# Three w_out quadrant sums added by GpSimd, other places for left operands and own blocks, and weighted x1 in split operands: a two-block kernel on eight cores

## The chip, the cores and the metric

The kernel runs as one launch on the eight cores of one Trainium2 chip. Every core runs the same program on its own inputs; there is no exchange between cores. The time of a run is in device microseconds (us), and it is that of the slowest core. Each core has five engines that run on their own and meet through semaphores: TensorE (PE in the profile), VectorE (DVE), ScalarE (ACT), GpSimd (POOL) and SyncE (SP, which here only issues DMAs). The 16 DMA engines of a core move the data that SP, ACT and POOL ask for.

## The reference

Two blocks follow one another on a sequence of 512 tokens of width 1024, in float32.

```python
h = rmsnorm(x, norm_g)
proj = h @ w_in                                  # qk, v, o, z_a, gates, u, z_b, qc, z_c
y_a = mlstm_branch(...) * silu(z_a)
y_b = pool_branch(...) * silu(z_b)
y_c = mem_attn_branch(...) * silu(z_c)
x1 = rmsnorm(x + concat([y_a, y_b, y_c]) @ w_out, final_norm_g)

p = x1 @ w_in_2 + b_in_2                         # a_u, a_v, q, k, v, r, a_low, g_a, g_b
y_a = spatial_gating(a_u, a_v, ...)
o = gla_chunked(q, k, v, log_f)                  # decayed linear attention over all past tokens
m = sigmoid(g_a) * y_a + sigmoid(g_b) * (norm(o) * silu(r))
h = layer_norm(alpha * x1 + m @ w_out_2)
out = layer_norm(alpha * h + square(relu(h @ w_ff1)) @ w_ff2)
```

## The kernel before

Each core computes the first block for the whole sequence up to its own 64 tokens (its input is shifted so that these come last), and the second block for its own 64 tokens alone. Up to about 343 us of the trace it is in the first block, behind that in the second.

**Split operands.** Where two arrays are multiplied in the first block, each is split into a rounded copy "hi" in float32r (an ACT copy) and the rest "lo" (a DVE subtraction, helper `lower`), and the helper `three` (lines 647 to 651) issues three float32r matmuls: hi by hi, hi by lo, lo by hi. A plain float32 matmul of the program stands in the trace as two instructions.

**w_out.** The product with w_out is done by 512x512 quadrants, in a scheme with fewer products, for which sums and differences of quadrants of y (left operands, `wo_left`) and of w_out (`WO_SUMS`: M5, M3, M6, M7, M4) are needed. M3 is a plain quadrant. The other four sums are made in two buffers `w_out_sums0` and `w_out_sums1` (`YOR`): SP loads a quadrant, and a DMA from POOL's queue with `accum_op=ALU.add` (`add_w_out`, line 2492) adds the next quadrant onto what lies there. M5, M6 and M4 follow one another in buffer 0, M3 and M7 in buffer 1, so each later sum waits until the one ahead of it in its buffer has been split. ACT and DVE split every sum (`wo_split`), every plain block (`split(WO)` to `split(WO + 3)`) and every left operand (`wo_left_hi`, `wo_left_lo`), in an order that is written out in the two functions `w_out_operands` (lines 1576 and 2218). PE runs eleven products of 24 matmuls in the order of `w_out_products`: M1, M2, block WO+2, M5, M2's second column with block WO+2, M3, M6, block WO+3 (first half), M7, block WO+3 (second half, with the first transposes of x1 in its middle), M4. `x1_squares`, `x1_scale` and `turn_row` turn the finished rows of x1, which first need the parts folded onto the residual.

**The own stream.** The weights of the second block come as 34 blocks of 2 MB (the last four have 1 MB), loaded by SP in their order (`load_own`) into a ring of 11 places. `place_of` gives each block its place; a block waits for the one that had its place before, and SP waits in order, so that a load that is held holds all behind it. Blocks 0 to 15 are for the stages ahead of the feed-forward (a_u is 2 and 3, r is 8 and 9, v2 is 10 and 11), 16 to 23 are ff1, 24 to 33 are ff2. Besides the places SP waits at three points: blocks from `EARLY_KEYS` on wait for the second key product, blocks from `LATE` (13) on for the last key product, and blocks from `LAST_PLACE` on (19 in the kernel before) for the end of `weighted_x1`.

**weighted_x1** (line 1190). The scores of the own 64 tokens of four heads against all tokens (`scores_t`, 128 x 4 x 256) multiply x1 (`residual`, 128 x 4 x 1024): 32 float32 matmuls of 256 columns (line 1199), then the sums of the scores (line 1203). The scores are finished by DVE's reduce at line 2367, which gives `own_scores`. Its result goes to `gla_values`, which multiplies it by v2 and adds a bias row times the sums of the scores.

**Bias rows.** POOL sets a part of `bias_rows_raw` to zero (line 2504, behind a wait for the first x1 square), then SP loads the bias rows.

## Time and profile before

| | us |
|---|---|
| three runs of the kernel | 532.71, 535.42, 572.92 |
| their median | 535.42 |
| the profiled execution, its own time | 531.1 |
| its span, slowest core (5) | 528.9 |
| spans of the eight cores | 524.0 to 528.9 |
| granted TensorE clock, mean of a core | 0.993 to 0.998 of full speed |
| PE busy in the span | 514.3 (97%) |
| DVE, ACT, POOL busy | 305.1, 223.3, 38.6 |

The span runs from the first to the last instruction of a core, and the execution's own time has 2.2 us more around it. Busy time is the time in which an engine has an instruction under way; matmuls are pipelined, so that one of 0.39 us can start every 0.23 us. All rows below are of core 5. A timeline row gives the start, the length, the engine, the line, the operation, what it writes from what it reads, the count, and in brackets how long the engine had been idle and what ended that.

### The profile page before, as it was taken

What the parts mean: (1) busy time and instruction counts of PE and PEld (TensorE: products, weight loads), DVE (VectorE), ACT (ScalarE), POOL (GpSimd) and SP (SyncE); (2) the same over time, 40 slices, a digit from 0 to 9 for tenths busy, and PEclk for the clock granted to TensorE, in tenths of its full rate; (3) what the DMA queues carried; (4) which work ended last, traced back from release to release, by engine and by line L of the source; (5) the groups of instructions that cost most, each with busy time, mean ns of one, the idle gap of its engine ahead of it and who ended that gap; (6) DMA issues with size and microseconds to landing.
All of it is one profiled execution on the core that took longest, in us unless ns stands there. A gap on an engine that the chain in (4) does not pass through costs nothing.

```text
span 528.9 us, 6784 instructions; the slowest of 8 cores (524.0 to 528.9 us)
## 1 busy us (share of the span) xinstructions
PE 514.3 (97%) x2749; PEld 383.0 (72%) x2749; DVE 305.1 (58%) x444; ACT 223.3 (42%) x298; POOL 38.6 (7%) x66
## 2 busy tenths in 40 slices
PE   8899999999999999999999999999999999999994
PEld 8788688888888888888888888883576774533331
DVE  2586869787878876677899867635336114300002
ACT  3686746667743316735356345438223002010100
POOL 0023100000000010000000102100000300200000
PEclk9999999999999999999999999999999999999998
DMA  8956797452222222220299776999989999999991
GB/s 189 356 206 220 193 321 185 99 194 79 81 80 81 79 81 56 106 92 11 78 281 186 136 246 200 320 328 355 348 297 321 327 333 311 300 359 340 342 344 66
DMA packets 13647, 112.77 MB, mean 213 GB/s; under 512 B 2092, under 2 KB 2924, under 8 KB 4528
## 3 DMA queue, kind: packets, MB, share of 16 engines
q1 hardware_dynamic: 11360, 101.28, 56.9%
q0 software_dynamic: 1888, 10.77, 10.1%
q8 instruction: 22, 0.36, 0.3%
q10 hardware_dynamic: 368, 0.28, 0.2%
q14 instruction: 9, 0.07, 0.1%
HBM read 112.06 MB, written 0.27 MB: 212 GB/s over the span
## 4 chain that ended last, share of the span: by engine, by line
PE 85%; DMA 10%; DVE 3%; ACT 1%; issue 1%; SPq 0%; POOLq 0%; DVEq 0%; POOL 0%
PE bank L649 19%; PE bank L651 19%; PE bank L650 19%; PE bank L1074 12%; DMA own_w<-in_w_own 6%; PE bank L1199 3%; DMA mem_k_w_and_mem_t<-in_first 3%; PE bank L1160 3%; PE bank L744 2%; PE bank L862 2%; DMA w_vo_sums<-in_vo_quadrants 1%; PE bank L1227 1%; DVE x_t_raw L1806 1%; PE bank L1109 1%; DVE qk L1908 1%
## 5 line engine op out<-in xcount | busy, mean ns | idle before, releaser
L649 PE MATMUL bank<-act_t_hi,w_hi 128*128 128x512 f32 x224 | 88.2, 394 | 1.3 <-DVE w_lo L1752 1.3
L651 PE MATMUL bank<-act_t_hi,w_lo 128*128 128x512 f32 x224 | 87.3, 390 | 0.0
L650 PE MATMUL bank<-act_t_lo,w_hi 128*128 128x512 f32 x224 | 87.2, 389 | 0.0
L1752 DVE TENSOR_TENSOR w_lo<-w_raw,w_hi 128x2048 fp32r<-128x2048 f32 (+1 forms) x22 | 43.8, 1998 | 23.9 <-ACT w_hi L1321 21.6
L649 PEld LDWEIGHTS bank<-act_t_hi,w_hi 128*128 128x128 f32 x224 | 42.1, 188 | 10.1 <-DVE w_lo L1752 1.7
L651 PEld LDWEIGHTS bank<-act_t_hi,w_lo 128*128 128x128 f32 x224 | 42.0, 188 | 8.9
L650 PEld LDWEIGHTS bank<-act_t_lo,w_hi 128*128 128x128 f32 x224 | 42.1, 188 | 8.4
L2416 DVE BATCH_NORM_STATS2 bn<-bank 128x6 f32<-128x512 f32 x2 | 1.4, 698 | 65.7 <-PE bank L1074 65.7
L1321 ACT ACTIVATE w_hi<-w_raw 128x2048 fp32r<-128x2048 f32 (+1 forms) x19 | 33.7, 1774 | 6.9 <-PE bank L651 6.9
L1074 PE MATMUL bank<-own_w,hidden_t 128*64 128x512 f32 x128 | 28.5, 595 | 1.7 <-DMA own_w<-in_w_own 1.7
L1074 PE MATMUL bank<-own_w,x_t_chunk 128*64 128x512 f32 x128 | 28.3, 595 | 0.0
L649 PE MATMUL bank<-w_hi,y_left_hi 128*128 128x512 f32 x72 | 28.2, 392 | 0.0
L1074 PE MATMUL bank<-own_w,h_t 128*64 128x512 f32 x128 | 28.1, 594 | 0.1
L651 PE MATMUL bank<-w_hi,y_left_lo 128*128 128x512 f32 x72 | 28.1, 390 | 0.0
L650 PE MATMUL bank<-w_lo,y_left_hi 128*128 128x512 f32 x72 | 28.0, 389 | 0.0
L1074 PEld LDWEIGHTS bank<-own_w,hidden_t 128*64 128x64 f32 x128 | 8.8, 137 | 20.0 <-issue 15.3
L1074 PEld LDWEIGHTS bank<-own_w,h_t 128*64 128x64 f32 x128 | 9.8, 137 | 16.3 <-issue 16.1
L1074 PEld LDWEIGHTS bank<-own_w,x_t_chunk 128*64 128x64 f32 x128 | 8.8, 137 | 17.0 <-issue 17.0
L1908 DVE SCALAR_TENSOR_TENSOR qk<-bank,vector_columns_sb,qk 128x511 f32<-128x511 f32 (+2 forms) x24 | 17.9, 747 | 4.2 <-ACT qk L1508 3.6
L1732 ACT ACTIVATE relu_rows<-bank 128x512 f32<-128x512 f32 x4 | 2.4, 597 | 39.2 <-PE bank L1074 39.2
L1529 ACT ACTIVATE y_left_hi<-y 128x1024 fp32r<-128x1024 f32 x9 | 9.4, 1055 | 22.1 <-PE bank L651 16.7
L649 PE MATMUL bank<-act_t_hi,k_w_hi 128*128 128x256 f32 x64 | 18.3, 285 | 0.0
(384 smaller groups left out, 1075.6 us busy)
## 6 DMA issues: line engine op xcount, KB each, us to landing
own_w<-in_w_own SPq DMA_DIRECT2D x30, 2048.0 KB, 16.7
w_raw<-in_w_blocks SPq DMA_DIRECT2D x19, 1024.0 KB, 5.4
w_vo_sums<-in_vo_quadrants POOLq DMA_DIRECT2D x4, 1024.0 KB, 8.7
w_out_sums<-in_wo_quadrants POOLq DMA_DIRECT2D x4, 1024.0 KB, 8.9
own_w<-in_w_own SPq DMA_DIRECT2D x4, 1024.0 KB, 32.0
w_vo_sums<-in_vo_quadrants SPq DMA_DIRECT2D x3, 1024.0 KB, 6.3
residual<-in_x SPq DMA_DIRECT2D x2, 1024.0 KB, 20.8
w_out_sums<-in_wo_quadrants SPq DMA_DIRECT2D x2, 1024.0 KB, 10.9
```

The lines of the kernel that those rows point to most:

```text
L649: pe.matmul(dst, lh, rh, start=start, stop=False, skip_group_check=onto)
L650: pe.matmul(dst, lh, rl, start=False, stop=False, skip_group_check=onto)
L651: return pe.matmul(dst, ll, rh, start=False, stop=stop, skip_group_check=onto)
L744: last = pe.transpose(dst[:, tile_of(i)], src(i), IDENT[:, :])
L862: last = pe.matmul(dst[:, c:c + P + 1], PP[h % 2][:, w:w + P], V[:, i, h, :], start=i == 0, stop=i == j)
L1074: last = pe.matmul(dst[half(e), :], x, w[:, kk, 512 * e:512 * e + 512], start=fresh and k == 0, stop=bool(end) and k == KC - 1)
L1160: last = pe.matmul(dst[i][:, :], X1O[:, k, :], w[:, kk, 512 * i:512 * i + 512], start=False, stop=k == KC - 1)
L1199: last = pe.matmul(dst[:, r], RES[:, j, tile_of(c)], PT[:, j, :], start=j == 0, stop=j == TT - 1)
L1321: act.activation(WH[slot_of(n)][:, c0:w], raw_of(n)[:, c0:w], ACT.Copy).then_inc(w_hi, 1)
L1529: act.activation(wo_left(x)[0][:, :, :], wo_left_of(x), ACT.Copy).then_inc(x_hi, 1)
L1752: return dve.tensor_tensor(dst, src, hi.bitcast(f32), ALU.subtract)
L1908: ins = dve.scalar_tensor_tensor(QK[:, c, back:S], b[:, 0:S - back], col(C_CW + 8 * (3 - back) + c), QK[:, c, back:S], ALU.mult, ALU.add)
```

## The change

Five things are changed.

1. The sums M6, M7 and M4 are no longer made by accumulating DMAs. SP loads the quadrant to be added plainly into one of two new buffers `w_out_quadrant0` and `w_out_quadrant1`, and POOL adds it with four TENSOR_TENSOR instructions of 128x512 each. M5 stays an accumulating DMA.
2. The new buffers lie where left operands lay; the left operands of slots 3 and 4 now lie where `act_t_lo` lay (from `TURNED + 16 K1` on), which the last product of the first block's inputs has left by then, and slots 1 and 2 have changed places.
3. `split(WO + 3)` stands ahead of M3's split on ACT and on DVE. The order in which own blocks 1, 2 and 3 are loaded, what they wait for, and `place_of` are changed.
4. POOL's zeros for the bias rows no longer wait for the first x1 square. The bias row of v is loaded once into one partition in place of four, without zeros ahead of it.
5. `weighted_x1` runs in split operands: ACT makes `x1_hi` and `scores_t_hi`, DVE makes `x1_lo` (in place of x1) and `scores_t_lo`, and PE runs 96 float32r matmuls in place of 32 float32 ones. The sums take eight float32r matmuls with one column of ones.

```diff
-    YLH, YLL = ([at(f"y_left{i}_{s}", [P, 4, 256], XS + 8 * K1 * i + o, f32r) for i in range(4)]
+    YLH, YLL = ([at(f"y_left{i}_{s}", [P, 4, 256], home + o, f32r)
+                 for i, home in enumerate((XS, XS + 16 * K1, XS + 8 * K1, TURNED + 16 * K1, TURNED + 24 * K1))]
                 for s, o in (("hi", 0), ("lo", 4 * K1)))
...
+    QUADRANT = [at(f"w_out_quadrant{i}", [P, 2048], XS + (24 - 8 * i) * K1) for i in range(2)]
...
+    X1H = at("x1_hi", [P, TT, D], TURNED + 16 * K1, f32r)
+    X1L = at("x1_lo", [P, TT, D], A, f32r)
...
-        WO_LEFT_SLOT = (0, 1, 2, 3, 0, 1, 2, 1, 2)
+        WO_LEFT_SLOT = (0, 1, 2, 3, 0, 4, 2, 4, 2)
...
         LATE = len(place_of)
-        place_of += [6, 7, 4, 9, 5, 0]
+        place_of += [6, 2, 9, 5, 4]
         LAST_PLACE = len(place_of)
...
-                pe.wait_ge(own_scores, 1)
-                for i in range(2): drained(pe, ("past", i))
+                pe.wait_ge(scores_lo, 1)
+                pe.wait_ge(x1_rows_lo, TT)
...
-                        last = pe.matmul(dst[:, r], RES[:, j, tile_of(c)], PT[:, j, :], start=j == 0, stop=j == TT - 1)
+                        last = three(dst[:, r], X1H[:, j, tile_of(c)], X1L[:, j, tile_of(c)], SCORES_H[:, j, :], SCORES_L[:, j, :],
+                                     j == 0, j == TT - 1)
...
-                    last = pe.matmul(dst[32 * j:32 * j + 32, 0:H * OWN], ONES[:, 0:32], PT[:, j, :], start=True, stop=True)
+                    pe.matmul(dst[0:1, 0:H * OWN], ONE[:, :], SCORES_H[:, j, :], start=j == 0, stop=False)
+                    last = pe.matmul(dst[0:1, 0:H * OWN], ONE[:, :], SCORES_L[:, j, :], start=False, stop=j == TT - 1)
...
                 wo_left_hi(4, M1)
+                split(WO + 3)
                 wo_split(M3, M2)
...
-                split(WO + 3)
...
+            act.wait_ge(x1_done, TT)
+            for j in range(TT):
+                act.activation(X1H[:, j, :], RES[:, j, :], ACT.Copy).then_inc(x1_rows_hi, 1)
...
+            act.wait_ge(own_scores, 1)
+            for i in range(2): drained(act, ("past", i))
+            act.activation(SCORES_H[:, :, :], PT[:, :, :], ACT.Copy).then_inc(scores_hi, 1)
...
+            def x1_rows_lower(j):
+
+                dve.wait_ge(x1_rows_hi, j + 1)
+                lower(X1L[:, j, :], RES[:, j, :], X1H[:, j, :]).then_inc(x1_rows_lo, 1)
+
+            for j in range(TT - 1): x1_rows_lower(j)
...
+            for i in range(2): drained(dve, ("past", i))
+            dve.wait_ge(scores_hi, 1)
+            lower(SCORES_L[:, :, :], PT[:, :, :], SCORES_H[:, :, :]).then_inc(scores_lo, 1)
+            x1_rows_lower(TT - 1)
...
+            def add_quadrant(i):
+
+                s = int(i == M7)
+                pool.wait_ge(quadrant_in[s], 16 * (1 + int(i == M4)))
+                for q in range(PARTS):
+                    c = slice(512 * q, 512 * q + 512)
+                    pool.tensor_tensor(YOR[s][:, c], YOR[s][:, c], QUADRANT[s][:, c], ALU.add).then_inc(quadrant_added, 1)
...
-            pool.wait_ge(vo_lo, wo_count(M5))
-            add_w_out(0, 1, 1)
-            pool.wait_ge(vo_lo, wo_count(M3))
-            add_w_out(1, 0, 1)
-            pool.wait_ge(vo_lo, wo_count(M6))
-            add_w_out(0, 1, 0)
+            for i, onto in zip(WO_ADDED, (M5, M3, M6)):
+                pool.wait_ge(vo_lo, wo_count(onto))
+                add_quadrant(i)
             pool.wait_ge(vo_lo, wo_count(M7))
+            pool.memset(BIAS_RAW[0:LO, :], 0.0).then_inc(zeros_set, 1)
             pool.wait_ge(squared, MT + TT + 1)
-            pool.memset(BIAS_RAW[0:LO, :], 0.0).then_inc(zeros_set, 1)
...
+            load_quadrant(0, 1, 1)
+            sp.wait_ge(*wo_done[M2])
+            load_quadrant(1, 0, 1)
+            sp.wait_ge(*wo_raw_of(M6)[1:])
+            load_quadrant(0, 1, 0)
             sp.wait_ge(w_lo, ENDS)
+            load_own(3)
+            sp.wait_ge(*wo_raw_of(M4)[1:])
             load_own(2)
```

**POOL's instructions, w_out to the first x1 square.** Before (w_out_sums0 and 1 are the two buffers of the sums; the names in brackets are the semaphores that an instruction waits for):

```order
L2488 DMA pool_w_sb_158<-in_pool_w 128x4x128 [waits mlstm_h_done]
L2492 DMA w_out_sums0_139<-in_wo_quadrants 128x2048 [waits w_quadrants0_loaded]
L2492 DMA w_out_sums0_139<-in_wo_quadrants 128x2048 [waits w_vo_lo]
L2492 DMA w_out_sums1_140<-in_wo_quadrants 128x2048 [waits w_vo_lo]
L2492 DMA w_out_sums0_139<-in_wo_quadrants 128x2048 [waits w_vo_lo]
L2504 MEMSET bias_rows_raw_198 32x512 [waits squares_summed,w_vo_lo]
L2459 TENSOR_SCALAR rstd_tmp_68<-mean_squares_66 128x1 [waits rstd_done,squares_summed]
L2460 TENSOR_TENSOR rstd_67<-rstd_tmp_68,minus_half_65 128x1 [waits pool_chain]
```

Now:

```order
L2522 DMA w_out_sums0_143<-in_wo_quadrants 128x2048 [waits w_quadrants0_loaded]
L2530 TENSOR_TENSOR w_out_sums0_143<-w_out_sums0_143,w_out_quadrant0_141 128x512 [waits w_out_quadrant0_in,w_vo_lo]
L2530 TENSOR_TENSOR w_out_sums0_143<-w_out_sums0_143,w_out_quadrant0_141 128x512 x3
L2530 TENSOR_TENSOR w_out_sums1_144<-w_out_sums1_144,w_out_quadrant1_142 128x512 [waits w_out_quadrant1_in,w_vo_lo]
L2530 TENSOR_TENSOR w_out_sums1_144<-w_out_sums1_144,w_out_quadrant1_142 128x512 x3
L2530 TENSOR_TENSOR w_out_sums0_143<-w_out_sums0_143,w_out_quadrant0_141 128x512 [waits w_out_quadrant0_in,w_vo_lo]
L2530 TENSOR_TENSOR w_out_sums0_143<-w_out_sums0_143,w_out_quadrant0_141 128x512 x3
L2538 MEMSET bias_rows_raw_206 32x512 [waits w_vo_lo]
L2489 TENSOR_SCALAR rstd_tmp_68<-mean_squares_66 128x1 [waits rstd_done,squares_summed]
```

Three DMAs issued by POOL have become twelve additions that it carries out itself, and the zeros stand behind them.

**SP's DMAs from the last block of w_out on.** w_raw0 is that block, own_w with a number is a place of the ring. Before:

```order
L2536 DMA w_raw0_49<-in_w_blocks 128x2048 [waits w_lo_done]
L2592 DMA final_g_all_152<-in_final_norm_g 128x1024
L2541 DMA own_w0_164<-in_w_own 128x4096 [waits w_lo_done]
L2598 DMA gate2_w_raw_208<-in_gla_w_gate2_2 16x512 x6
L2601 DMA bias_rows_raw_198<-in_bias_rows 16x512 [waits bias_rows_zeros_set]
L2601 DMA bias_rows_raw_198<-in_bias_rows 16x512
L2541 DMA own_w8_172<-in_w_own 128x4096 [waits x_lo_done]
L2541 DMA own_w1_165<-in_w_own 128x4096 [waits vo_first_product]
L2541 DMA own_w3_167<-in_w_own 128x4096 [waits bank_full7]
L2541 DMA own_w2_166<-in_w_own 128x4096 [waits bank_full1]
L2541 DMA own_w4_168<-in_w_own 128x4096
```

Now:

```order
L2624 DMA final_g_all_156<-in_final_norm_g 128x1024
L2629 DMA w_out_quadrant0_141<-in_wo_quadrants 128x2048
L2629 DMA w_out_quadrant1_142<-in_wo_quadrants 128x2048 [waits w_block_used]
L2629 DMA w_out_quadrant0_141<-in_wo_quadrants 128x2048 [waits w_out_quadrant_added]
L2573 DMA own_w0_168<-in_w_own 128x4096 [waits w_lo_done]
L2573 DMA own_w4_172<-in_w_own 128x4096 [waits w_out_quadrant_added]
L2641 DMA gate2_w_raw_216<-in_gla_w_gate2_2 16x512 x6
L2644 DMA bias_rows_raw_206<-in_bias_rows 16x512 [waits bias_rows_zeros_set]
L2644 DMA bias_rows_raw_206<-in_bias_rows 16x512
L2573 DMA own_w8_176<-in_w_own 128x4096 [waits x_lo_done]
L2573 DMA own_w1_169<-in_w_own 128x4096 [waits vo_first_product]
```

The first own block (place 0) now stands behind the third quadrant's load, and that load waits for M6's additions; the second one waits for M4's additions.

**DVE's instructions from v_hat to the score-weighted x1.** Before:

```order
L2354 TENSOR_SCALAR v_hat_196<-v_hat_196,mean_var_82,rstd_67 128x1024 [waits rstd_done,sg_v_var]
L2363 TENSOR_TENSOR level_scores_188<-bank0,level_masks_204 64x512 [waits own_tables_in,bank_full0,q_decayed,k_decayed]
L2363 TENSOR_TENSOR level_scores_188<-bank1,level_masks_204 64x512 [waits bank_full1]
L2363 TENSOR_TENSOR level_scores_188<-bank5,level_masks_204 64x512 [waits bank_full5]
L2363 TENSOR_TENSOR level_scores_188<-bank7,level_masks_204 64x256 [waits bank_full7]
L2367 TENSOR_REDUCE scores_t_195<-level_scores_188 64x256 [waits bank_free5,bank_free7,bank_free1,bank_free0]
L2372 TENSOR_TENSOR u_gelu_rows_211<-u_gelu_rows_211,gate_a_rows_212 128x512 [waits bank_free6,bank_free2]
L2375 COPY score_weighted_x1_t_215<-bank1 128x512 [waits bank_full1]
```

Now:

```order
L2373 TENSOR_SCALAR v_hat_204<-v_hat_204,mean_var_82,rstd_67 128x1024 [waits rstd_done,sg_v_var]
L1771 TENSOR_TENSOR x1_lo_189<-residual_120,x1_hi_188 128x1024 [waits x1_rows_hi] x3
L2389 TENSOR_TENSOR level_scores_196<-bank0,level_masks_212 64x512 [waits own_tables_in,bank_full0,q_decayed,k_decayed]
L2389 TENSOR_TENSOR level_scores_196<-bank1,level_masks_212 64x512 [waits bank_full1]
L2389 TENSOR_TENSOR level_scores_196<-bank5,level_masks_212 64x512 [waits bank_full5]
L2389 TENSOR_TENSOR level_scores_196<-bank7,level_masks_212 64x256 [waits bank_full7]
L2393 TENSOR_REDUCE scores_t_203<-level_scores_196 64x256 [waits bank_free5,bank_free7,bank_free1,bank_free0]
L1771 TENSOR_TENSOR scores_t_lo_191<-scores_t_203,scores_t_hi_190 128x1024 [waits scores_t_hi,bank_free3,bank_free2]
L1771 TENSOR_TENSOR x1_lo_189<-residual_120,x1_hi_188 128x1024 [waits x1_rows_hi]
L2402 TENSOR_TENSOR u_gelu_rows_219<-u_gelu_rows_219,gate_a_rows_220 128x512 [waits bank_free6,bank_free2]
L2405 COPY score_weighted_x1_t_223<-bank1 128x512 [waits bank_full1]
```

Three subtractions for x1 stand ahead of the level scores, and two more subtractions stand between the reduce that ends the scores and PE's product.

## Rows read from the trace of the kernel before

**Rows 1.** The page, the span in 40 slices: busy tenths of PE and DMA.

```profile
PE   8899999999999999999999999999999999999994
...
DMA  8956797452222222220299776999989999999991
```

**Rows 2.** The chain that ended last, 455 us to the end: start, us, what.

```profile
482.84 7.04 PE bank L1074 x32
...
489.90 30.18 DMA own_w<-in_w_own
...
520.12 1.96 PE bank L1074 x8
```

**Rows 3.** Waits of PE over the span: total us, times, longest us.

```profile
PE bank L1074 <- DMA own_w<-in_w_own: 1.7, 3, 0.7
```

**Rows 4.** Windows of 10 us: busy by engine, clock, DMA share, GB/s.

```profile
380.00:390.00 10.00, 10.00 (x83) 9.92 (x83) 3.90 (x15) 4.49 (x4) 1.02 (x2) 1.00 0.98 347
390.00:400.00 10.00, 10.00 (x56) 4.82 (x54) 6.67 (x9) 2.14 (x4) 0.00 (x0) 1.00 0.77 275
```

**Rows 5.** Timeline of PE, first matmul of w_out and first transpose of x1.

```profile
273.59 0.39 PE L649 MATMUL bank<-w_hi,y_left_hi 128*128 128x512 f32 x1
...
325.27 1.04 PE L744 MATMUL bank<-ident,residual 128*128 128x128 f32 x8
```

**Rows 6.** Timeline of DVE in w_out.

```profile
289.93 2.29 DVE L1752 TENSOR_TENSOR w_lo<-w_out_sums,w_hi 128x2048 fp32r<-128x2048 f32 x1
292.14 1.22 DVE L1752 TENSOR_TENSOR y_left_lo<-y,y_left_hi 128x1024 fp32r<-128x1024 f32 x1
...
298.48 2.29 DVE L1752 TENSOR_TENSOR w_lo<-w_out_sums,w_hi 128x2048 fp32r<-128x2048 f32 x1
...
320.66 1.31 DVE L2205 SCALAR_TENSOR_TENSOR residual<-residual,rstd,final_g_all 128x1024 f32<-128x1024 f32 x1
```

**Rows 7.** Timeline of ACT in w_out.

```profile
312.83 1.90 ACT L1536 ACTIVATE w_hi<-w_out_sums 128x2048 fp32r<-128x2048 f32 x1
317.82 1.06 ACT L1402 ACTIVATE squares_sink<-residual 128x1024 f32<-128x1024 f32 x1 [3.09 <-DVE residual L2184]
...
325.91 1.09 ACT L1558 ACTIVATE act_t_hi<-bank 128x512 fp32r<-128x512 f32 x2 [0.21 <-PE bank L744]
```

**Rows 8.** Timeline of SP in w_out.

```profile
278.91 0.51 SPq L2592 DMA_DIRECT2D final_g_all<-in_final_norm_g  x1
```

**Rows 9.** Timeline of POOL: the power for a root, the zeros of v's bias.

```profile
319.97 0.58 POOL L2460 TENSOR_TENSOR rstd<-rstd_tmp,minus_half 128x1 f32<-128x1 f32 x1
...
409.92 0.96 POOL L2512 MEMSET v_bias_rows<- 128x1024 f32 x1 [26.26 <-DVE scores_t L2367]
```

**Rows 10.** Timeline of PE: half of the keys, then weighted_x1 and its sums.

```profile
350.69 0.28 PE L649 MATMUL bank<-act_t_hi,k_w_hi 128*128 128x256 f32 x1
...
356.44 0.38 PE L1139 MATMUL bank<-ident,q_own_rows 128*128 128x128 f32 x2
...
413.19 14.08 PE L1199 MATMUL bank<-scores_t,residual 128*128 128x256 f32 x64
427.21 0.64 PE L1203 MATMUL bank<-scores_t,ones 128*32 128x256 f32 x8
```

**Rows 11.** Timeline of DVE, key weights and scores.

```profile
345.71 2.36 DVE L1752 TENSOR_TENSOR k_w_lo<-own_w,k_w_hi 128x1024 fp32r<-128x1024 f32 x2
...
403.62 1.53 DVE L2363 TENSOR_TENSOR level_scores<-bank,level_masks 64x512 f32<-64x512 f32 x2 [4.13 <-PE bank L1186]
...
406.57 3.29 DVE L2367 TENSOR_REDUCE scores_t<-level_scores 64x256 f32<-64x1792 f32 x1
```

**Rows 12.** Timeline of ACT, key weights.

```profile
344.59 2.03 ACT L1565 ACTIVATE k_w_hi<-own_w 128x1024 fp32r<-128x1024 f32 x2
```

**Rows 13.** Own block 17: its issue by SP and its time to landing.

```profile
L2541 SPq DMA_DIRECT2D own_w<-in_w_own x1: 328/328/328, 409.9 to 409.9; - x1
...
DMA to landing us min/median/max: 18.7/18.7/18.7
```

More of the change, by code:

```diff
@@ L350, in two_blocks @@
         quad_raw = [sem(f"w_quadrants{s}_loaded") for s in range(QUADS)]
+        quadrant_in, quadrant_added = [sem(f"w_out_quadrant{i}_in") for i in range(2)], sem("w_out_quadrant_added")
         quad_sum = [sem(f"w_quadrants{s}_summed") for s in range(QUADS)]
@@ L557, in two_blocks @@
             streams.append(a["w_own"][i][:, 0:(k1 - k0) * (c1 - c0)].rearrange("p (k c) -> p k c", k=k1 - k0))
-        place_of = [9, 8, 0, 1, 3, 2, 4, 9]
+        place_of = [9, 8, 4, 0, 1, 3, 2, 9]
         EARLY_KEYS = len(place_of)
-        place_of += [5, 0, 1, 3, 2]
+        place_of += [5, 4, 0, 1, 3]
         LATE = len(place_of)
-        place_of += [6, 7, 4, 9, 5, 0]
+        place_of += [6, 2, 9, 5, 4]
         LAST_PLACE = len(place_of)
-        place_of += [(10, 1, 3, 2, 6, 7, 4, 9, 5, 0)[(i - LAST_PLACE) % 10] for i in range(LAST_PLACE, len(streams))]
+        place_of += [(7, 10, 0, 1, 3, 6, 2, 9, 5, 4)[(i - LAST_PLACE) % 10] for i in range(LAST_PLACE, len(streams))]
         def loads_of(i):
@@ L1231, in gla_values @@
                         used(last, g)
-                        pe.wait_ge(v_bias_in, 16 * TT)
+                        pe.wait_ge(v_bias_in, 16)
                         for h in order:
-                            pe.matmul(dst[h % 2][half(h // 2), 0:DV], PSUMS[:, OWN * h:OWN * h + OWN], V_BIAS[:, h // 2, DV * (h % 2):DV * (h % 2) + DV],
+                            pe.matmul(dst[h % 2][half(h // 2), 0:DV], PSUMS[0:1, OWN * h:OWN * h + OWN], V_BIAS[0:1, h // 2, DV * (h % 2):DV * (h % 2) + DV],
                                       start=False, stop=False)
@@ L1718, in _ @@
             b = full(act, "sums")
-            ins = act.activation(PSUMS[:, :], b[:, 0:H * OWN], ACT.Copy)
+            ins = act.activation(PSUMS[:, :], b[0:1, 0:H * OWN], ACT.Copy)
             free(ins, "sums")
@@ L2225, in w_out_operands @@
                 for t in range(2): wo_first_fold(t)
+                split(WO + 3)
                 wo_split(M3)
@@ L2232, in w_out_operands @@
                 wo_sum(M7)
-                split(WO + 3)
                 wo_left_lo(7)
@@ L2605, in _ @@
             sp.wait_ge(*wo_done[M7])
-            load_own(3)
-            full(sp, ("wo", 6, 1))
             load_own(4)
```

22 lines of the change are left out of this document (13 added, 9 removed).

## Prediction

> **What bounds the kernel now.** I read the page's 40 slices first, then the chain that ended last, PE's waits, windows of 10 us, and at the end the timelines of the stretches that the change touches.
>
> The slices show two resources in use at once [rows 1]. PE is busy in nine tenths or more of nearly every slice up to the last. The DMA engines are little used from about 120 to 250 us, and from about 330 us on they are busy nearly without a gap. So the first block is PE's, and the second block is PE's and the own stream's together. The chain tells which of the two ends it: PE's ff1 runs without a gap up to 489.9 us, and from there the chain is 30.18 us of own-block loading, then the last eight matmuls [rows 2]. But PE waits little inside those 30 us: all its waits for own blocks are 1.7 us, in three pieces [rows 3]. The two limits lie 1.7 us apart. A PE that is faster by itself gives nothing, as long as the last blocks land when they do now; a stream that is faster by itself can give at most 1.7 us. To gain more, both have to come sooner.
>
> Where does the stream get its start? In the slice from 390 to 400 us the DMA share falls to 0.77 [rows 4]: block 13 and those behind it wait until PE has done the last key product, and by then nearly everything ahead of them has landed. From there on the stream is full to its end. So what is loaded sooner ahead of that point does not end the stream sooner. PE sets the point, and PE has no gap between w_out and it.
>
> **The change part by part.** The sum is made against the profiled execution's own time, 531.1 us (span 528.9 and 2.2 around it). That stands 4.3 below the median of the three runs shown and 1.6 below the lowest of them; the nearest two runs have a middle of 534.1, and I add 3.0 at the end for it.
>
> *Sums by POOL.* In w_out PE starts a matmul every 0.227 us: from the first one at 273.59 to the first transpose at 325.27 there are nine products of 24 and half of a tenth, 228 in all [rows 5]. So PE reaches M3 (sixth product) at 300.8, M6 (seventh) at 306.2, M7 (ninth) at 317.1, M4 (eleventh) behind the transposes at about 330. Before, M6 is split by 300.8 [rows 6], 5.4 us early, so the accumulating DMAs cost PE nothing, and taking them away gives PE nothing. The question is whether the additions are as early. M6's quadrant is loaded behind the last block of w_out and the final norm's weights, issued at 278.9 [rows 8]; these are 2.5 MB with it, 7 to 9 us at the 347 and 275 GB/s of two windows [rows 4], and the tail of M5's accumulating DMA is ahead of them: I take 290. Then come four additions of 128x512, an ACT split like M4's 1.90 and a DVE split of 2.29 [rows 6, 7]. To be ready at 306.2, the four may take until 301.9: 12 us from 290, 3.0 us each.
>
> The trace has no POOL addition of two arrays. From below it is DVE's time for half of a 128x1024 subtraction, 0.61 us [rows 6]. From above: POOL's one-element TENSOR_TENSOR takes 0.58, and zeros write 1024 elements in 0.96 [rows 9]; a fixed part of 0.58 and three streams (two read, one written) of 512 at that rate give 0.58 + 3 x 0.48 = 2.0 us. I take 1.2, near the fixed part and the zeros' own rate, which are POOL's rows. Four are then 4.8 us, with bounds 2.4 and 8.0. All twelve are 14.4, between 7 and 24. The Trainium skill's GPSIMD Engine Reference (3.1 Elementwise) gives 4497 ns for an addition of 2048 float32 elements a partition; by it four would be some 4.5 us, which is an estimate from that page, and no run here shows it yet.
>
> Unhindered, M6 is ready at 290 + 4.8 + 4.3 = 299, M7's additions follow M3's split and M4's follow M6's, and nothing comes late. But DVE is dense here, and its splits read two arrays as the additions do. If the two take turns, the splits of WO+3 and M3 and two left operands (2 x 2.29 + 2 x 1.22 = 7.0 us [rows 6]) stand between M6's additions: 290 + 7.0 + 4.8 = 301.8, just at the 301.9. M4's additions then end near 316, 3.5 us later than ACT now splits M4 at 312.8 [rows 7]. ACT's squares of x1 and DVE's first scaling, now ending at 322.0 [rows 6, 7], follow M4's split; PE wants that row at 325.3 [rows 5]. That margin of 3.3 us would be just used up. I take +0.8 us for a short wait on PE, with bounds 0 and 13 (the second rival).
>
> *WO+3's split ahead of M3's.* It takes 2.29 us of DVE ahead of M3's split, which now ends at 292.2 [rows 6], 8.6 us ahead of its product. Cost 0; the cover is those 8.6 us.
>
> *Own blocks and bias zeros.* SP's order puts the first own block behind a load that waits for M6's additions (about 301 in place of 304), the second behind M4's additions, and the fifth needs the same bank as before. By 336 us four blocks have been asked for in both kernels, in the new one about 6 us sooner at the fourth. For the end this is 0, by the gate above. The zeros come sooner, but ACT's next work waits for PE's transposes at 325.9 [rows 7]: 0 as well. On the other side, the place in `act_t_lo` is kept for x1_hi, so only five blocks in place of six are released between the gate and the end of weighted_x1. Block 17, the fifth of them, lands at 409.9 + 18.7 = 428.6 [rows 13]; the next is released when weighted_x1 ends, at about 425. The queue is still fed, by a margin of 1 to 3 us. I take +0.2, with bounds 0 and 2.
>
> *Split weighted_x1.* Before: 64 instructions from 413.19 to 427.21, 14.0 us, and the sums 0.6 [rows 10]. After: 96 float32r matmuls of 256 columns, as in the keys, where 48 of them take 350.69 to 356.44, 0.120 us each [rows 10]: 11.5 us. The sums are eight such, 0.96. That is 14.6 - 12.5 = 2.1 us less PE time. The operands: four ACT copies of 1.0 us (as the key weights [rows 12]) lie where ACT waits for PE; three DVE subtractions of 1.2 us [rows 11] fit into the 4.13 us that DVE is idle before the level scores [rows 11]. Behind the reduce, which ends at 409.86 [rows 11], there come one ACT copy and two DVE subtractions, 1.0 + 2.4 = 3.4 us, and PE's r product ends at 413.2 [rows 10]: a wait of 0.1 to 0.4. So PE comes out of the stage 1.8 us sooner. What is late next is the stream: it ends no sooner, so 0 of these 1.8 reach the end. Bounds: 0 and -3.5 (the 1.8 and the 1.7 of waits).
>
> *The sum.* +0.8 + 0.2 + 0 = +1.0: 532.1 for an execution like the profiled one, and 535.1 with the 3.0.
>
> **The rivals.**
>
> *Both limits move.* If the stream's last blocks land sooner too, PE's 1.8 us and up to 1.7 us of waits are gained: 535.1 - 1.0 - 3.5 = 530.6. For it: the windows show the share below 1 now and then, and the plain loads take less of the queues than the accumulating DMAs. Against it: the gate at the keys, and the same bytes behind it.
>
> *DVE and POOL shut each other out (slower).* The place is M6 to M4 in w_out. It decides from 3.0 us for an addition, waits included, on; below that there is cover. At 2.0 us an addition and turns with DVE, M6's sum comes at 290 + 8.0 + 7.0 = 305, 3.1 late; M7's follows after 8.0 us and three more DVE instructions (2.29 + 2 x 1.22 = 4.7 us), at 317.7, M4's after about as much, at 330; a split on ACT and on DVE, two folds, the square, the root and the scaling follow (about 8.5 us), and the first transposes, due at 325.3, come at 338: 13 us late. Between cover and that end lies a typical price of 6: 540. All of it reaches the end, since the gate at the keys is PE's. For it: DVE's density in these rows. Against it: DVE has gaps behind each split in which it waits for ACT or PE. The Trainium skill's page SBUF — State Buffer (Who interferes with whom) states that a DVE instruction with two SBUF inputs and a GpSimd instruction that reads SBUF lock each other out for a whole instruction. By that rule the turns above are the rule and not the exception; whether the trace agrees is open, since POOL has no such instruction before.
>
> *The split scores are late.* If the chain of 3.4 us takes 2 us more (ACT or DVE still held), PE waits 2 us at 413, the next blocks are released 2 us later, and the stream's margin is gone: about +2, 537.
>
> **How the numbers follow.** The forecast (the stream ends as now, a short wait in w_out, 533.5 to 537) gets 0.5; both limits moving 0.2; the lock-out 0.2, a third of it beyond +10.7; the late scores 0.1. The range goes from 530.5 (the first rival's end) to 542 (the lock-out's typical price and some). 2% is 10.7 us, about what a measurement of this kernel can tell from no change. Faster by more would need over 10.7 us, and no case gives more than 4.5 from the forecast: 0.02, for scatter. Slower by more is the far end of the lock-out: 0.07. Within: 0.91.
>
> **What would show it.** Right: POOL additions of 0.6 to 2.0 us; PE without a wait over 1 us between 300 and 330; matmuls of 0.12 us each in weighted_x1; a DMA share that dips at the last key product; waits of PE for own blocks at the end that are larger than 1.7 us. Wrong: own blocks in ff2 landing sooner relative to the gate; a PE wait for w_lo or for x1's rows in w_out of several us; a start of weighted_x1 more than 1 us behind r's last matmul.

## The result and the profile of the changed kernel

The changed kernel takes 540.88 us (median of six runs, 539.64 to 542.83), the kernel before on the same chip 534.17 (median of six): a ratio of 1.0137, 95% interval 1.0116 to 1.0159, some 7 us slower. The forecast was 535.1, 1.0 above the 534.1 it started from, with a range of 530.5 to 542.0. The profiled execution of the changed kernel has 539.64 us of its own time and a span of 537.9; its slowest core is 1, and rows are of that core where nothing else is said. Some executions of several of these kernels have cores at a granted clock of 0.81 from about 393 us on and take 548 us or more; ratios leave them out, and as e7, e8 and e9 below ran nearly always so, for a reason that no run shows, only the undisturbed cores of these three are read.

The slices come first, as in [rows 1]. (The first two lines are busy tenths, the last but one is TensorE's granted clock in tenths.)

```profile
PE   7989999999999999999999996999999999999994
DVE  3587859787788867678889866642529413400002
POOL 0115000000000010000003971100000100200000
PEclk9999999999999999999999998799999999999998
DMA  8976998542212222222397439498979999999992
```

PE has one dip that it did not have before, in the slice from 323 to 336 us, and the clock falls in this slice and in the next. POOL has three slices of work just ahead of the dip. These are its rows, the timeline from 285 us on and then the durations of line 2530 (min/median/max in ns):

```profile
291.19 27.67 POOL L2530 TENSOR_TENSOR w_out_sums<-w_out_sums,w_out_quadrant 128x512 f32<-128x512 f32 x12 [17.55 <-DMA w_out_quadrant<-in_wo_quadrants]
318.80 0.52 POOL L2538 MEMSET bias_rows_raw<- 32x512 f32 x1
```

```profile
L2530 POOL TENSOR_TENSOR w_out_sums<-w_out_sums,w_out_quadrant x12: 1293/2296/3340, 291.2 to 317.6; 128x512 f32<-128x512 f32 x12
```

The shortest of the twelve additions took 1.29 us, the middle one 2.30, the longest 3.34, and POOL was busy with them without a gap from 291 to 319 us. Beside them stand DVE's instructions that read two arrays, in its timeline of the same stretch:

```profile
292.67 3.38 DVE L1771 TENSOR_TENSOR w_lo<-w_out_sums,w_hi 128x2048 fp32r<-128x2048 f32 x1
295.98 2.31 DVE L1771 TENSOR_TENSOR y_left_lo<-y,y_left_hi 128x1024 fp32r<-128x1024 f32 x1
298.21 1.27 DVE L2195 TENSOR_TENSOR residual<-residual,bank 128x512 f32<-128x512 f32 x2
```

The split took 3.38 in place of 2.29, the left operand 2.31 in place of 1.22 [rows 6]: 1.09 more each, a little less than one addition. The additions' 2.30 and 3.34 are 1.0 and 2.05 over the shortest, a little less than a DVE instruction of 1.22 and of 2.29. So whichever engine came second waited until the other's instruction was done. The folds, which read one array and a PSUM bank, kept about 0.6 each, and an addition beside them, at 299.40, took 1.30.

ACT's and PE's timelines show what this made late:

```profile
318.89 1.92 ACT L1548 ACTIVATE w_hi<-w_out_sums 128x2048 fp32r<-128x2048 f32 x1 [6.25 <-POOL w_out_sums L2530]
323.90 1.06 ACT L1414 ACTIVATE squares_sink<-residual 128x1024 f32<-128x1024 f32 x1 [3.09 <-DVE residual L2203]
...
332.13 0.63 ACT L1617 ACTIVATE bias_rows_hi<-bias_rows_raw 16x512 fp32r<-16x512 f32 x1 [5.40 <-DMA bias_rows_raw<-in_bias_rows]
```

```profile
325.07 0.51 PE L659 MATMUL bank<-w_hi,y_left_hi 128*128 128x512 f32 x1 [3.18 <-DVE residual L2195]
...
336.77 1.94 PE L754 MATMUL bank<-ident,residual 128*128 128x128 f32 x8 [3.51 <-DVE act_t_lo L1771]
```

M4's split on ACT starts at 318.89, where it started at 312.83 [rows 7]. PE waits twice, where it had not waited. (The other cores have the same two waits, of 0.9 to 3.3 and 0.6 to 4.9 us.) The first wait, 3.18 us, is for a fold on DVE that stands behind DVE's half of that split. The second, 3.51 us, comes ahead of the second row's transposes; PE waits for `act_t_lo`, the split of the first row. The chain of waits tells why that was late, in order of time:

```profile
317.61 1.26 POOL w_out_sums L2530
318.89 0.33 SPq L2573
...
323.15 0.42 SPq L2644
...
323.61 8.44 DMA bias_rows_raw<-in_bias_rows
...
332.13 0.63 ACT bias_rows_hi L1617
332.79 0.64 ACT bias_rows_hi_lo L1618
...
335.95 0.68 DVE act_t_lo L1771
```

SP waited for M4's sum, issued a 2 MB own block, then the gate's weights and then the bias rows; these took up to 8.44 us to land behind the block, where they took 3.0 us in the kernel before. ACT splits them ahead of x1's first row, so the row stood behind them. ACT's timeline of the kernel before, core 5, already had a wait for the same rows, short enough that ACT's work on them was done when PE's transposes of 325.27 were:

```profile
323.10 0.63 ACT L1605 ACTIVATE bias_rows_hi<-bias_rows_raw 16x512 fp32r<-16x512 f32 x1 [2.45 <-DMA bias_rows_raw<-in_bias_rows]
```

The windows of 5 us show the clock behind each wait (columns as in [rows 4]):

```profile
320.00:325.00 5.00, 1.90 (x9) 1.24 (x7) 4.08 (x4) 1.91 (x3) 0.00 (x0) 1.00 0.86 262
325.00:330.00 5.00, 4.93 (x17) 3.97 (x18) 3.62 (x4) 1.61 (x4) 2.43 (x4) 0.66 0.97 263
330.00:335.00 5.00, 3.26 (x17) 2.44 (x15) 1.50 (x4) 2.80 (x5) 0.00 (x0) 1.00 1.04 330
335.00:340.00 5.00, 3.23 (x12) 2.98 (x13) 4.63 (x10) 2.53 (x5) 0.00 (x0) 0.56 0.95 377
340.00:345.00 5.00, 5.00 (x18) 3.96 (x18) 3.19 (x4) 1.76 (x3) 0.00 (x0) 0.76 0.19 79
```

With each of the two waits the granted clock falls to half speed for a few microseconds (1.2 in place of 2.4 GHz), and the matmuls start 0.43 us apart in place of 0.23.

What of the later program? The first of these lines is the keys' (hi by hi) in the kernel before, the second the first product that uses weighted_x1's result:

```profile
L649 PE MATMUL bank<-act_t_hi,k_w_hi x64: 277/283/365, 335.3 to 391.3; 128*128 128x256 f32 x64
...
L1227 PE MATMUL bank<-own_w,score_weighted_x_t x64: 379/379/430, 428.8 to 436.4; 128*64 128x256 f32 x64
```

And the same two in the changed kernel:

```profile
L659 PE MATMUL bank<-act_t_hi,k_w_hi x64: 277/283/362, 345.8 to 401.8; 128*128 128x256 f32 x64
...
L1239 PE MATMUL bank<-own_w,score_weighted_x_t x64: 379/379/430, 437.6 to 445.5; 128*64 128x256 f32 x64
```

The keys start 10.5 us later (345.8 on core 1 against 335.3 on core 5, the slowest core of each kernel; core 1 of the kernel before has 335.4) and end as much later. From the last key to the product behind weighted_x1 it was 37.5 us and is 35.8: the 1.7 us of the split weighted_x1. From the last key to the end of the span it is 137.6 us before and 136.1 now. So on the slowest core the loss is made ahead of the keys, in w_out and the transposes.

### The profile page after: what moved, and what is told of

The parts are those of the page before. It is cut to its first block and busy times, and to the rows that moved or that the text cites. A ratio compares the mean times of both kernels' runs of the same rounds, so it can differ in the third digit from the quotient of the medians.

```text
span 537.9 us, 6869 instructions; the slowest of 8 cores (528.4 to 537.9 us)
## 1 busy us (share of the span) xinstructions
PE 517.0 (96%) x2781; PEld 383.8 (71%) x2781; DVE 315.5 (59%) x449; ACT 228.5 (42%) x303; POOL 61.0 (11%) x71
## 5 line engine op out<-in xcount | busy, mean ns | idle before, releaser
L659 PE MATMUL bank<-w_hi,y_left_hi 128*128 128x512 f32 x72 | 29.6, 412 | 3.2 <-DVE residual L2195 3.2
L2530 POOL TENSOR_TENSOR w_out_sums<-w_out_sums,w_out_quadrant 128x512 f32<-128x512 f32 x12 | 27.7, 2343 | 17.6 <-DMA w_out_quadrant<-in_wo_quadrants 17.6
L660 PE MATMUL bank<-w_lo,y_left_hi 128*128 128x512 f32 x72 | 29.5, 410 | 0.0
L661 PE MATMUL bank<-w_hi,y_left_lo 128*128 128x512 f32 x72 | 29.4, 409 | 0.0
L2489 POOL TENSOR_SCALAR rstd_tmp<-mean_squares 128x1 f32<-128x1 f32 (+1 forms) x14 | 7.0, 503 | 146.6 <-DVE mean_squares L1982 80.0
L659 PEld LDWEIGHTS bank<-w_hi,y_left_hi 128*128 128x128 f32 x72 | 14.5, 202 | 6.7 <-issue 3.6
```

What stands on the lines that cost most here:

```text
L659: pe.matmul(dst, lh, rh, start=start, stop=False, skip_group_check=onto)
L660: pe.matmul(dst, lh, rl, start=False, stop=False, skip_group_check=onto)
L661: return pe.matmul(dst, ll, rh, start=False, stop=stop, skip_group_check=onto)
L2489: link(pool.tensor_scalar(RTMP[:, 0:w], src, mean, eps, ALU.mult, ALU.add))
L2530: pool.tensor_tensor(YOR[s][:, c], YOR[s][:, c], QUADRANT[s][:, c], ALU.add).then_inc(quadrant_added, 1)
```

## The experiments

Two costs are suspected: POOL's additions, and the bias rows behind an own block. Ratios are to the kernel before on the same chip, with 95% intervals.

**e1: the sums by accumulating DMAs again, all else as changed.**

```diff
-            for i, onto in zip(WO_ADDED, (M5, M3, M6)):
-                pool.wait_ge(vo_lo, wo_count(onto))
-                add_quadrant(i)
+            pool.wait_ge(vo_lo, wo_count(M5))
+            add_w_out(0, 1, 1)
+            pool.wait_ge(vo_lo, wo_count(M3))
+            add_w_out(1, 0, 1)
+            pool.wait_ge(vo_lo, wo_count(M6))
+            add_w_out(0, 1, 0)
...
-            load_quadrant(0, 1, 1)
...
-            load_quadrant(1, 0, 1)
...
-            load_quadrant(0, 1, 0)
```

> The changed kernel, but the sums for M6, M7 and M4 are again made by accumulating DMAs on POOL's queue; the order of the first own blocks, the operand places and the split weighted_x1 stay as changed. Theory (POOL's adds and DVE's two-array instructions shut each other out, and this makes M4's sum 6 us late): the waits of PE behind M7's folds (3.2 us) and ahead of the second row's transposes (3.5 us) go, and the time is 6 to 9 us below the changed kernel's 540.9, at 532 to 535, 0.996 to 1.002 of the kernel before. Rival 1 (the late bias rows come from the order of SP's loads, not from the adds): 3 us or more of it stay, 536 to 538. Rival 2 (the ring with one place less, or the split weighted_x1, costs the time): 539 to 541.

Measured: 1.0063 (1.0048 to 1.0078). About half of the loss stays, as the first rival said, so the additions are not the only cause. On the slowest core PE's waits from 290 to 345 us are one:

```profile
PE bank L753 <- DVE act_t_lo L1770: 5.0, 1, 5.0
```

The wait behind the folds is gone. The wait for the first row's split has become longer: the bias rows are still behind an own block, and land after 8.4 us. The cores differ: where M4's sum is split from 315.3 or 315.5 on (cores 0 and 7) PE waits 5.0 and 5.8 us, and where that is at 310.6 or 309.6 (cores 2 and 5) SP gets to the bias rows some 7 us sooner and PE has no wait. So the place of the rows costs time where M4's sum, for which SP waits, is late.

**e3: the bias rows ahead of that own block, the additions kept.**

```diff
-            sp.wait_ge(*wo_raw_of(M4)[1:])
-            load_own(2)
             for i in range(6):
...
             sp.wait_ge(zeros_set, 1)
             for i in range(2):
...
+            sp.wait_ge(*wo_raw_of(M4)[1:])
+            load_own(2)
```

> The changed kernel, but SP issues the gate's weights and the bias rows ahead of the own block that waits for M4's adds. Theory (the wait of 3.5 us ahead of the second row's transposes is the bias rows that land at 332, behind a 2 MB block; the clock falls after it): bias rows land by 324, that wait falls under 1 us, PE's wait of 3.2 us behind M7's folds stays, the time is 3 to 6 us less than the changed kernel's 540.9, at 535 to 538. Rival (x1's rows are late by themselves, because M4's split is): the wait stays at 2 us or more and the time within 1.5 us of 540.9.

Measured: 1.0065 (1.0044 to 1.0086), median 535.07 us. The rows now take 3.1 us to land, and ACT starts on them at 326.36 without an idle time; SP's issue and ACT's split:

```profile
318.95 0.78 SPq L2642 DMA_DIRECT2D bias_rows_raw<-in_bias_rows  x2
```

```profile
326.36 0.63 ACT L1617 ACTIVATE bias_rows_hi<-bias_rows_raw 16x512 fp32r<-16x512 f32 x1
```

PE's waits on this kernel's slowest core, 4, from 290 to 345 us:

```profile
PE bank L659 <- DVE residual L2195: 2.0, 1, 2.0
PE bank L754 <- DVE act_t_lo L1771: 1.6, 1, 1.6
```

The wait ahead of the second row fell from 3.5 to 1.6 us, not under 1 as expected; the one behind the folds is 2.0. What is left, 0.65%, is the price of the additions alone, as far as e5 below shows no other cost.

**e5: both repairs.** The edits of e1 and e3 together.

> The changed kernel with the sums by accumulating DMAs again and the bias rows ahead of the own block that waits for M4's sum: both suspected costs taken away. Theory (the two costs are the adds and the place of the bias rows, nothing else): no PE wait over 1 us between 300 and 345 us, and with the 0.2% that the split weighted_x1 gave alone a ratio to the kernel before of 0.995 to 1.000. Rival (another part of the change, the order of the own blocks or the operand places, costs too): ratio 1.002 to 1.006, with the PE waits gone and own blocks landing later.

Measured: 1.0000 (0.9985 to 1.0014). The two costs are as large as the whole net loss: taking the additions away gave 0.74% (1.0137 to 1.0063, e1), the place of the bias rows 0.72% (1.0137 to 1.0065, e3), and both together 1.37%. One PE wait is left on the slowest core from 290 to 345 us, over the 1 us expected:

```profile
PE bank L753 <- DVE act_t_lo L1770: 1.6, 1, 1.6
```

The split weighted_x1 is in e5 too, and alone it takes 0.23% off (e2, next). So the rest of the change (the order of the own blocks, WO+3's earlier split, the operand places) may cost about as much, with the wait that is left; the intervals allow nothing too, and no run parts it.

**e2: the kernel before with the split weighted_x1 alone.** The hunks of the change on `X1H` to `SCORES_L`, on `weighted_x1`, its operands, the sums and the bias row, and the ring without place 7 up to there:

```diff
-        place_of += [6, 7, 4, 9, 5, 0]
+        place_of += [6, 4, 9, 5, 0]
...
-        place_of += [(10, 1, 3, 2, 6, 7, 4, 9, 5, 0)[(i - LAST_PLACE) % 10] for i in range(LAST_PLACE, len(streams))]
+        place_of += [(7, 10, 1, 3, 2, 6, 4, 9, 5, 0)[(i - LAST_PLACE) % 10] for i in range(LAST_PLACE, len(streams))]
```

> The kernel before with the split weighted_x1 alone (x1 and the scores in hi and lo parts, sums and bias row in one row, ring place 7 kept free for x1_hi as far as the end of weighted_x1). The prediction's step: PE leaves the stage some 1.8 us sooner, the own stream ends no sooner, and the time is within 1 us of the kernel before, ratio 0.998 to 1.002. Rival 1 (both limits move): 1.8 to 3.5 us less, ratio 0.9935 to 0.9965. Rival 2 (the place kept free starves the stream): 1 to 4 us more, ratio 1.002 to 1.008.

Measured: 0.9977 (0.9960 to 0.9994), 1.2 us less by its middle. The value lies between the step's range and the first rival's. The keys and the next product on its slowest core, 2:

```profile
L654 PE MATMUL bank<-act_t_hi,k_w_hi x64: 278/283/365, 334.9 to 391.0; 128*128 128x256 f32 x64
...
L1234 PE MATMUL bank<-own_w,score_weighted_x_t x64: 379/379/431, 426.7 to 434.7; 128*64 128x256 f32 x64
```

The same core's waits of PE for own blocks:

```profile
PE bank L1079 <- DMA own_w<-in_w_own: 3.4, 3, 2.4
```

35.7 us between the two, 1.8 less than before; and the waits for own blocks grew from 1.7 [rows 3] to 3.4. In the profiled executions the median over the cores from the last key to the end is 136.8 us in both kernels. There PE's gain turns into waits for the stream, as the prediction had it; where the 1.2 us of the times come from, these traces don't show. Of the kernels here whose time could be compared, this is the only one ahead of both.

**e4: one addition of 128x2048 for each sum.**

```diff
-        WO_ADDED, PARTS = (M6, M7, M4), 4
+        WO_ADDED, PARTS = (M6, M7, M4), 1
...
-                    c = slice(512 * q, 512 * q + 512)
+                    c = slice(2048 * q, 2048 * q + 2048)
```

> The changed kernel with one POOL add of 128x2048 for each sum in place of four of 128x512. Theory (whole instructions shut each other out): each add waits for one DVE instruction at most and takes 4.5 to 5 us otherwise, so the three come to 17 to 22 us of POOL time instead of 27.7, M4's sum is ready 2 to 6 us sooner than 318.8, and DVE instructions beside them are stretched by up to 4.7 us but few of them; the time is 2 to 5 us less than 540.9, at 536 to 539. Rival (POOL shares a port's bandwidth with DVE and is slower by that, whatever the cut): an add takes 8 to 10 us, the three 25 to 29, and the time stays at 539 to 542.

Measured: 1.0039 (1.0021 to 1.0057), 0.98% or some 5 us less than the changed kernel, the far end of the 2 to 5 expected. POOL's three additions, and DVE's split beside the first:

```profile
294.10 5.02 POOL L2530 TENSOR_TENSOR w_out_sums<-w_out_sums,w_out_quadrant 128x2048 f32<-128x2048 f32 x1 [20.21 <-DMA w_out_quadrant<-in_wo_quadrants]
301.35 5.48 POOL L2530 TENSOR_TENSOR w_out_sums<-w_out_sums,w_out_quadrant 128x2048 f32<-128x2048 f32 x1 [2.23 <-DVE w_lo L1771]
310.20 5.54 POOL L2530 TENSOR_TENSOR w_out_sums<-w_out_sums,w_out_quadrant 128x2048 f32<-128x2048 f32 x1 [3.37 <-DVE w_lo L1771]
```

```profile
294.57 6.70 DVE L1771 TENSOR_TENSOR w_lo<-w_out_sums,w_hi 128x2048 fp32r<-128x2048 f32 x1
```

16.0 us of POOL in place of 27.7 for the same 6144 columns. If the two engines shared a bandwidth, the cut would not matter. With turns by whole instructions a sum waits for one DVE instruction and not for up to four, and DVE waits once for each: 6.70 is its 2.29 and 4.41 of the addition. DVE loses more, 9.6 us in three stretched instructions against 4.7 in the changed kernel, but M4's sum is ready at 315.7, 3.1 us sooner.

**e6: whole additions and the bias rows first.** The edits of e4 and e3 together.

> The changed kernel with one POOL add of 128x2048 a sum and the bias rows ahead of the own block. If the two repairs, of 0.72% and 0.98% of the time alone, mend different waits, they add up to 1.0137 - 0.0072 - 0.0098, a ratio to the kernel before of 0.996 to 0.999. If they mend the same wait (whole adds let the bias rows go sooner, too), the ratio stays where the better of the two alone stood, 1.001 to 1.005. In either case the adds take 5 to 5.6 us each.

Measured: 1.0028 (1.0013 to 1.0044). The repairs do not add up: with M4's sum sooner, the own block and the bias rows went out sooner too (the bias rows landed after 6.9 us at the most in e4). What whole additions still cost is 0.28%, against 0.65% for the cut ones (e3).

**e7 and e8: copies, and memsets, in the place of the additions.** One line each:

```diff
-                    pool.tensor_tensor(YOR[s][:, c], YOR[s][:, c], QUADRANT[s][:, c], ALU.add).then_inc(quadrant_added, 1)
+                    pool.tensor_copy(YOR[s][:, c], QUADRANT[s][:, c]).then_inc(quadrant_added, 1)
...
+                    pool.memset(YOR[s][:, c], 1.0).then_inc(quadrant_added, 1)
```

> The changed kernel with twelve POOL copies of the loaded quadrant (one array read) in the place of the twelve additions, so the three sums lack their first quadrant and the output is not the reference's. If the two engines shut each other out only where each reads two arrays: a copy takes under 1.3 us, DVE's two-array instructions beside it keep 1.22 and 2.29 us, M4's split on ACT starts before 314, and the time is 532 to 536. If any POOL instruction that reads SBUF is shut out by a two-array instruction of DVE: copies of 1.8 to 2.4 us on the mean, DVE instructions stretched by 0.5 to 1.1 us, M4's split after 315, and 536 to 541.

> The changed kernel with twelve POOL memsets of 128x512 in the place of the twelve additions, so the three sums are ones and the output is not the reference's. If what shuts the engines out is POOL reading SBUF: memsets of one same duration, under 0.7 us, beside DVE instructions of 1.22 and 2.29 us that are not stretched by more than 0.05 us. If any POOL instruction with SBUF is shut out: memsets of up to 2.3 us, and DVE's 2.29 us stretched by about one memset, as the copies stretched it to 2.70.

Their sums are not the reference's, and their times (549 us and more) can't be compared, so the time part of e7's expectation stays untested; the durations on undisturbed cores (3 of e7, 0 of e8) are plain. First e7, the durations of line 2530 and DVE's timeline:

```profile
L2530 POOL COPY w_out_sums<-w_out_quadrant x12: 610/616/2666, 292.4 to 306.6; 128x512 f32<-128x512 f32 x12
```

```profile
292.60 2.70 DVE L1771 TENSOR_TENSOR w_lo<-w_out_sums,w_hi 128x2048 fp32r<-128x2048 f32 x1
295.22 1.63 DVE L1771 TENSOR_TENSOR y_left_lo<-y,y_left_hi 128x1024 fp32r<-128x1024 f32 x1
```

And the same of e8:

```profile
L2530 POOL MEMSET w_out_sums<- x12: 525/527/531, 293.0 to 303.7; 128x512 f32 x12
```

```profile
293.08 2.29 DVE L1771 TENSOR_TENSOR w_lo<-w_out_sums,w_hi 128x2048 fp32r<-128x2048 f32 x1
295.28 1.22 DVE L1771 TENSOR_TENSOR y_left_lo<-y,y_left_hi 128x1024 fp32r<-128x1024 f32 x1
```

A copy reads one array and is half as long as an addition, but it is shut out as well: one took 2.67 us, and DVE's two instructions were 0.41 longer each. That is neither of e7's two cases whole: most copies kept 0.62, and M4's split came at 310.3 to 312.6 on the four cores, not late. Memsets, which read nothing, all take 0.53 us, and DVE keeps 2.29 and 1.22. With the folds, whose second array lies in PSUM, it is POOL's reading of SBUF and DVE's second SBUF array that shut each other out. The page SBUF — State Buffer of the Trainium skill (Who interferes with whom) puts it so: a DVE instruction with two SBUF inputs contends with a GpSimd instruction that reads SBUF, not with one that only writes. These three traces agree with it on both halves.

**e9: DVE makes the three sums itself,** one instruction of 128x2048 each, with the bias rows first as in e3.

```diff
+            def wo_add(i):
+                s = int(i == M7)
+                dve.wait_ge(quadrant_in[s], 16 * (1 + int(i == M4)))
+                dve.tensor_tensor(YOR[s][:, :], YOR[s][:, :], QUADRANT[s][:, :], ALU.add).then_inc(quadrant_added, 1)
...
                 wo_split(M3)
+                wo_add(M6)
...
+                wo_add(M7)
                 wo_sum(M7)
+                wo_add(M4)
```

> The changed kernel with the three sums added by DVE itself, one instruction of 128x2048 each, in DVE's order where a sum is first wanted, and the bias rows ahead of the own block. Theory (POOL's adds cost DVE as much as they take, since only one of the two engines works at a time): each addition takes 2.3 us, 6.9 us of DVE in place of some 10 us of stretched instructions and 27.7 of POOL; M4's split on ACT at 312 to 316; PE waits of under 2 us in w_out; ratio to the kernel before 0.996 to 1.001. Rival (DVE has no room in w_out and POOL's adds did take work from it): PE waits of 3 us or more for w_lo or for the folds, ratio 1.004 to 1.012.

> The same kernel as in the run with DVE's own adds and the bias rows ahead of the own block; in that run the die without a lower clock had spans of 525.6 to 530.6 us and no PE wait over 1 us between 310 and 345 us. Theory: ratio to the kernel before of 0.996 to 1.001, 1% or more below the changed kernel. Rival (DVE has no room): 1.004 to 1.012.

Measured: in the first series 530.3 us once (the kernel before there: 532.42) and 548 to 609 in seven others, in the second eight of 547.8 to 550.7. The recorded ratio of the second, 1.0315 (1.0281 to 1.0350), compares unlike executions and is no price of the sums; whether this kernel is the faster one stays open. On the undisturbed cores, with spans of 524.8 to 528.2 us in the second, the mechanism is as the theory has it; DVE's rows of core 2:

```profile
290.18 2.28 DVE L2166 TENSOR_TENSOR w_out_sums<-w_out_sums,w_out_quadrant 128x2048 f32<-128x2048 f32 x1
292.38 1.22 DVE L1771 TENSOR_TENSOR y_left_lo<-y,y_left_hi 128x1024 fp32r<-128x1024 f32 x1
```

Three additions of 2.28 us are 6.8 us of DVE, nothing beside them is stretched, M4's split on ACT starts at 309.64, and this core has no PE wait from 290 to 345 us. On this core DVE had the room that the change looked for on POOL.

**e10: matmuls of ones where PE waits,** to hold the clock up.

```diff
+                keep_warm(12, 2)
                 wo_product(4, block_w[WO + 3], 6, onto=(vo_added, 9), end=True, between=lambda: turn_row("x1T", x1_done, 0))
+                keep_warm(14, 4)
                 turn_row("x1T", x1_done, 1)
```

> The changed kernel with matmuls of ones, whose results nobody reads, where PE waits: 12 ahead of the last M2 product of w_out (2 to 3 us) and 14 ahead of the second row's transposes (about 3 us). Nothing else gets sooner by them. Theory (each of the two waits is paid a second time by the stretch at half clock behind it): the granted clock stays at 1.0 from 325 to 345 us, the waits stay, and the time falls by 2 to 5 us below the changed kernel's, ratio to the kernel before of 1.004 to 1.010. Rival (the clock falls all the same, or its fall costs nothing because operands are late anyway): ratio 1.012 to 1.016.

Measured: 1.0143 (1.0118 to 1.0168), as the rival said. The clock stayed up; the windows of its slowest core, 5:

```profile
325.00:330.00 5.00, 5.00 (x29) 4.23 (x28) 3.64 (x4) 1.00 (x3) 1.98 (x3) 1.00 0.84 254
335.00:340.00 5.00, 3.67 (x20) 3.15 (x21) 5.00 (x8) 3.25 (x5) 0.00 (x0) 1.00 0.89 370
```

Its last key starts at 398.8 us, 3.5 sooner than on the same core of the changed kernel (402.3), but the span is only 0.4 shorter (536.9 against 537.3): PE's waits for own blocks behind it are 3.2 us in place of 0.5. On cores whose waits had been short the matmuls of ones took longer than the waits: core 4's first key comes at 338.7 in place of 336.8. So the dip is real, and taking it away gave nothing that can be measured here.

**e11: the first two own blocks without a wait for the sums,** on top of e5.

```diff
-            sp.wait_ge(*wo_raw_of(M6)[1:])
             sp.wait_ge(w_lo, ENDS)
             load_own(3)
+            load_own(2)
...
-            sp.wait_ge(*wo_raw_of(M4)[1:])
-            load_own(2)
```

> As the run with accumulating DMAs and the bias rows first, but the first two own blocks are asked for as soon as the last block of w_out is split (about 293 us), without a wait for M6's and M4's sums. The prediction's step (own blocks that are asked for sooner ahead of the last key product give nothing at the end): ratio within 0.002 of that run's 1.000. Rival 1 (they take the queues from the accumulating DMAs, whose sums come late): PE waits for w_lo or the folds of 2 us or more and a ratio of 1.003 to 1.010. Rival 2 (the stream gains): 0.992 to 0.997.

Measured: 1.0060 (1.0039 to 1.0081), the first rival; PE waits 3.2 and 3.0 us for the folds on cores 2 and 7. The 4 MB and the accumulating DMAs are in the queues together; the split of M4 on ACT (core 0):

```profile
319.00 1.92 ACT L1547 ACTIVATE w_hi<-w_out_sums 128x2048 fp32r<-128x2048 f32 x1 [4.17 <-DMA w_out_sums<-in_wo_quadrants]
```

M4's sum came at 319.0, in e5 at 316.6 on its slowest core. The step "own blocks sooner are worth 0" holds for the order in the change (e5), but not without a bound: sooner still, they cost what is in the queues beside them.

## Why the prediction missed

- **Sums by POOL: the term was +0.8 us; the additions alone cost 0.65 to 0.74% (e3, e1 against the change), some 3.5 to 4 us.** The price of one addition was right (1.2 taken, 1.29 measured where DVE left it alone), the first quadrant's arrival too (290 taken, 291.2), and so was the taking of turns, by which M6's sum would be ready at 301.8; it was ready at 300.7. By the prediction's own limit, 3.0 us for an addition with its waits, set by M6, there was cover: they took 2.3 on the mean. What was mis-sized is the end of the series: M4's additions "near 316" ended at 318.8. And the margin of 3.3 us was counted for x1's first row alone: the last product with WO+3 goes into the banks of M7, so it waits for M7's fold, which stands behind M4's split on DVE. PE waited there first, 3.2 us.
- **Bias zeros and own blocks: the term was 0, and this is the step that failed outright.** The prediction put "the second" own block behind M4's additions in SP's order and stopped there. SP's queue goes on: the gate's weights and the bias rows stand behind that block. They were issued at 323.15, behind 2 MB, and landed at 332, while the text held that "ACT's next work waits for PE's transposes at 325.9". ACT splits the bias rows ahead of what it takes from those transposes, and the wait of 2.45 us for them stood in the trace of the kernel before, between two rows that were read [rows 7]. e3 gives 0.72% for it and e1 leaves 0.63%, 3.4 to 3.9 us: half of the loss. The +0.2 for the place kept free for x1_hi was not measured alone; e2, which has it too, came out below the kernel before.
- **WO+3's split ahead of M3's: 0.** e5 holds it with the rest at 1.0000; it was not tested alone.
- **The split weighted_x1: 1.8 us of PE.** Measured 1.7 and 1.8 (two traces). That 0 of it reaches the end was too strict by the times: e2 has 1.2 us less (0.3 to 2.1). Its traces bear the step out, with waits for own blocks grown by 1.7 on its slowest core. In the change this gain is inside the 1.37%.
- **The rivals.** The lock-out was given 0.2 and a typical 540, and the time was 540.9; but its own price is about 3.5 us and not 6, and the bias rows made up the rest. That the number fits is chance. Both limits moving did not happen, and the split scores were not late: the stretch from the last key to the product behind weighted_x1 is 1.7 us shorter.
- The clock behind PE's waits was no part of the sum. It is in the trace, but e10 shows no gain from holding it up.

## What to carry to other kernels

Before work is given to POOL because it is idle, look at what DVE does beside it: POOL instructions that read SBUF and DVE instructions with two SBUF arrays took turns by whole instructions here, so the time of POOL's work is its own and up to one DVE instruction for each piece, and cutting it finer makes the series longer (27.7 us in twelve pieces, 16.0 in three). When a wait is put into SP's order, follow the queue past the load that it was put in for, to the small ones behind it, and ask which engine needs them first. A gain on PE behind a full weight stream can turn into waits for that stream: here 1.8 us on PE were 1.2 in the time, with an interval from 0.3 to 2.1.

## What the runs showed of the hardware that was not expected

- The same 6144 columns of additions took POOL 27.7 us in twelve pieces and 16.0 us in three, beside the same DVE work, which was stretched by 4.7 us and by 9.6.
- A copy on POOL of 128x512 takes 0.61 us, an addition 1.29 and a memset 0.53; the copy is shut out, the memset is not.
- 64 KB of bias rows took 3.0 us to land in the kernel before and 8.4 behind a 2 MB block of the same queue.
- Waits of 3.2 and 3.5 us on PE each came with a stretch at a granted clock of 0.5.
